# Expert turns: tokens gathered as rows, a last turn without a gather, sums by halves, and three earlier weight splits

## The edit

The gather in the loop now multiplies disp (kept in the reduced format of the fast matmul) by H itself, which GpSimd has split into a high and a low part during the first turn: eight matmuls of 512 columns that give the tokens as rows. ScalarE copies them to xg, and TensorE transposes them inside the last down product, after its first quarter. The gather of the first turn stays as it was. The last turn is taken out of the loop and has no gather; five filler matmuls stand in its place. The final sums go by halves of the width over four PSUM banks, with filler matmuls around them, and each half of X is transposed as soon as both of its tiles are summed. The first piece of the next block is loaded as its ring slots come free and split in the last chunk of the last turn. On the way in, GpSimd splits the first expert piece, before its row power, and VectorE the second. The next block's exponential table is loaded ahead of its first norm.

```diff
+LAST_BANKS = (6, 7, 1, 3)
...
-        disp = scr[:, 4096:4352].rearrange("p (t s) -> p t s", t=T)
+        disp_r = over_scr("disp_r", 4096, [P, T, P])
+        disp = disp_r[:].bitcast(F32)
+        rows_h = nc.alloc_sbuf_tensor_at("rows_h", [P, T, D], F32R, offset=proj_at + 4 * 2048)
+        rows_l = nc.alloc_sbuf_tensor_at("rows_l", [P, T, D], F32R, offset=sm_at)
+        xg = scr[:, 5632:6656]
...
-            done = sp.snap(last * MOE_PIECES + MOE_PIECES)
-            sp.to_reg(done)
-            sp.wait_ge(e_lo, done)
-            freed = range(base - RING, base)
+            for i in range(RING):
+                done = sp.snap(last * MOE_PIECES + (MOE_PIECES - RING + i + 1))
+                sp.to_reg(done)
+                freed[base - RING + i] = done
...
+                if layer == 1:
+                    first, raw = before_moe, raw_of[before_moe - 1] + 1
+                    pool.wait_ge(e_hi, 1)
+                    pool.tensor_tensor(Wl[:, first % SPLITS, :], ring[:, raw % RING, :],
+                                       Wh[:, first % SPLITS, :].bitcast(F32), ALU.subtract).then_inc(first_lo, 1)
                 row_power(0)
             pool.memset(dispT[:].bitcast(F32), 0.0).then_inc(zeroed, 1)
-            second, raw = before_moe + 1, raw_of[before_moe - 1] + 2
-            pool.wait_ge(e_hi, PRIMED)
-            pool.wait_ge(e_lo, 1)
-            pool.wait_ge(router_a, 2)
-            pool.tensor_tensor(Wl[:, second % SPLITS, :], ring[:, raw % RING, :], Wh[:, second % SPLITS, :].bitcast(F32),
-                               ALU.subtract).then_inc(e_lo, 1)
+            pool.wait_ge(e_xg, 2)
+            for t in range(T):
+                pool.tensor_copy(rows_h[:, t, :], H[:, t, :]).then_inc(rows_split, 1)
+            for t in range(T):
+                pool.wait_ge(rows_split, t + 1)
+                pool.tensor_tensor(rows_l[:, t, :], H[:, t, :], rows_h[:, t, :].bitcast(F32),
+                                   ALU.subtract).then_inc(rows_split, 1)
...
+                def gather_rows():
+
+                    for half in range(2):
+                        for t in range(T):
+                            for part_ in (rows_h, rows_l):
+                                mm = pe.matmul(PS[:, 6 + half, :], disp_r[:, t, :],
+                                               part_[:, t, half * 512:half * 512 + 512],
+                                               start=(t == 0 and part_ is rows_h), stop=(t == T - 1 and part_ is rows_l))
+                        mm.then_inc(e_row, 1)
+
+                def turn_gathered(it):
+
+                    for half in range(2):
+                        pe.wait_ge(e_xr, it * 2 + (half + 1))
+                        for i in range(HALF):
+                            k = half * HALF + i
+                            mm = pe.transpose(PS[:, 2 + half, i * P:i * P + P], xg[:, k * P:k * P + P], ident[:])
+                        mm.then_inc(e_gath, 1)
...
+                last = pe.value_load(nit[0:1, 1:2], min_val=EXPERTS - 1, max_val=2 * EXPERTS - 1)
+
+                def idle(n, bank):
+
+                    for k in range(n):
+                        pe.matmul(PS[:, bank, :], xgh[:, k, :], xgh[:, 0:HALF, :].rearrange("p k s -> p (k s)"), start=True,
+                                  stop=True)
+
+                def turn_of_expert(it, more):
...
+                    def down(j, amid=None):
                         pe.wait_ge(e_T, it * J1 + (j + 1))
                         for half in range(2):
                             w = split_slot(part(), 2, D)
                             for i in range(2):
                                 k = 2 * half + i
+                                if k == 1 and amid:
+                                    amid()
...
                     turn_rows(J1 - 1)
-                    pe.wait_ge(e_disp, it + 2)
                     pe.wait_ge(e_dts, it + 1)
                     pe.wait_ge(e_acc, it * 4 + 4)
-                    gather()
-                    down(J1 - 1)
-                pe.wait_ge(e_yl, steps * 2 + 2)
-                pe.wait_ge(e_xg, steps * 2 + 2)
-                for k in range(4):
-                    if k >= 2:
-                        pe.wait_ge(e_acc, steps * 4 + (k - 1))
-                    combine(k)
-                pe.wait_ge(e_acc, steps * 4 + 4)
+                    if more:
+                        pe.wait_ge(e_disp, it + 2)
+                        pe.wait_ge(rows_split, 2 * T)
+                        gather_rows()
+                        down(J1 - 1, lambda: turn_gathered(it))
+                    else:
+                        idle(5, 2)
+                        down(J1 - 1)
+
+                with pe.Fori(0, last) as it:
+                    turn_of_expert(it, True)
+                turn_of_expert(last, False)
+
+                idle(4, 2)
+                for k, (half, t) in enumerate(BY_HALF):
+                    pe.wait_ge(e_yl, last * 2 + (half + 3))
+                    for part_, first in ((yeh, True), (yel, False)):
+                        mm = pe.matmul(PS[:, LAST_BANKS[k], :], dispT[:, t, :], part_[:, half * 512:half * 512 + 512],
+                                       start=first, stop=not first)
+                    mm.then_inc(e_comb, 1)
+                idle(3, 5)
+                for half in range(2):
+                    pe.wait_ge(e_acc, last * 4 + (2 * half + 6))
+                    turn_half(X, half)
+                idle(4, 5)
...
                 if layer == 0:
-                    for half in range(2):
-                        turn_half(X, half)
...
                     split_to(MOE_PIECES)
                     high_turned(J1 - 1)
                     if more:
+                        for half in range(2):
+                            act.wait_ge(e_row, it * 2 + (half + 1))
+                            act.activation(xg[:, half * 512:half * 512 + 512], PS[:, 6 + half, :],
+                                           ACT.Copy).then_inc(e_xr, 1)
                         split_to(MOE_PIECES + 1)
-                    high_rows(it * 2 + 3)
-                    if more:
+                        high_rows(it * 2 + 3)
                         split_to(MOE_PIECES + PRIMED)
+                    else:
+                        past_moe[0] = True
+                        c.piece = before_moe - 1
+                        act.wait_ge(e_down, it * J1 + (J1 + 1))
+                        ahead()
...
+                c.piece = before_moe
...
+                    act.activation(st[:, 0:8], ident[:, 0:8], ACT.Exp)
...
-                dve.wait_ge(e_hi, 1)
-                dve.tensor_tensor(Wl[:, base % SPLITS, :], ring[:, raw % RING, :], Wh[:, base % SPLITS, :].bitcast(F32),
-                                  ALU.subtract).then_inc(e_lo, 1)
+                dve.wait_ge(e_hi, PRIMED)
+                dve.wait_ge(first_lo, 1)
+                dve.tensor_tensor(Wl[:, (base + 1) % SPLITS, :], ring[:, (raw + 1) % RING, :],
+                                  Wh[:, (base + 1) % SPLITS, :].bitcast(F32), ALU.subtract).then_inc(e_lo, PRIMED)
...
                     split_to(MOE_PIECES)
                     low_turned(J1 - 1)
                     if more:
                         split_to(MOE_PIECES + 1)
-                    low_rows(it * 2 + 3)
-                    if more:
+                        low_rows(it * 2 + 3)
                         split_to(MOE_PIECES + PRIMED)
+                    else:
+                        past_moe[0] = True
+                        c.piece = before_moe - 1
+                        ahead()
...
-                for k in range(4):
-                    accumulate(k, last + 1)
+                for k, (half, t) in enumerate(BY_HALF):
+                    dve.wait_ge(e_comb, last * 4 + (k + 5))
+                    add_part(t, half, LAST_BANKS[k], last + 1)
                 dve.wait_ge(e_acc, last * 4 + 8)
-                past_moe[0] = True
+                c.piece = before_moe
...
+                    norm(col2(layer, "attn", 8), BY_HALF[0:2])
                     ahead()
-                    norm(col2(layer, "attn", 8), BY_HALF)
+                    norm(col2(layer, "attn", 8), BY_HALF[2:4])
```

More of the change, by code:

```diff
@@ L123, in build @@
         HTl = sb("HTl", [P, KC, S], F32R)
+        proj_at = nc.sbuf_base
         proj = sb("proj", [P, T, IN2])
@@ L131, in build @@
         far_w = nc.alloc_sbuf_tensor_at("far_w", [P, TAPS, P], F32, offset=ht_at)
+        sm_at = nc.sbuf_base
         SM = sb("SM", [P, 2, 4, S])
@@ L290, in build @@
         e_gath = sem("e_gath")
+        e_row = sem("e_row")
+        e_xr = sem("e_xr")
+        rows_split = sem("rows_split")
+        first_lo = sem("first_lo")
         e_xh = sem("e_xh")
@@ L604, in _ @@
             c = Count()
-            freed = range(0)
+            freed = {}
             users = []
@@ L609, in load @@
                 r = len(users)
-                if r >= RING and r - RING not in freed:
+                if r - RING in freed:
```

(40 more changed lines are left out.)

## The program it belongs to

```python
def moe_swiglu(h, router, wg, wu, wd):
    logits = (xt @ router).astype(jnp.float32)           # xt: 256 tokens x 1024
    top_logit, top_e = lax.top_k(logits, TOP_K)
    gate = jax.nn.softmax(top_logit, axis=-1)
    ...
    def expert_block(args):
        xb, e = args                                     # tokens of one expert
        return swiglu(xb, wg[e], wu[e], wd[e])           # (silu(x wg) * (x wu)) wd, hidden width 3584

    ys = lax.map(expert_block, (xs, blk_e)).reshape(n_slots, d)
    ys = ys * slot_gate[:, None].astype(ys.dtype)
    out = jax.ops.segment_sum(ys, slot_tok, num_segments=n_tok + 1)[:n_tok]
...
            x = x + moe_swiglu(h, moe_router[i], moe_w_gate[i], moe_w_up[i], moe_w_down[i])
```

## Baseline

| | before |
|---|---|
| median of three runs | 2471.08 us |
| profiled execution, its own time | 2471.08 us |
| span of its trace | 2469.4 us |
| TensorE busy | 2405.7 us (97%) |
| VectorE busy | 1786.4 us (72%) |
| ScalarE busy | 1456.6 us (59%) |
| chain that ended last | TensorE 84%, issue 8%, VectorE 5%, ScalarE 3% |
| 600 to 1450 us (expert turns) | 850.00 us: TensorE 850.00, VectorE 761.11, ScalarE 625.71 busy; granted clock 1.00 |
| 570 to 600 us (way in) | 30.00 us: TensorE 25.32 busy; granted clock 0.94 |
| 1574 to 1590 us (way out) | 16.00 us: TensorE 12.48 busy; granted clock 0.89 |

### One profiled run, no edit

One profiled execution on the slowest core, in us unless ns is written; L12 is line 12 of the kernel. 1 busy time (PEld: TensorE's weight loads), 2 busy tenths in 40 slices (PEclk: granted clock), 3 DMA queues, 4 the chain that ended last, 5 costly groups with the idle time before them and its releaser, 6 DMA issues.

```text
span 2469.4 us, 31668 instructions
## 1 busy us (share of the span) xinstructions
PE 2405.7 (97%) x11847; PEld 2006.8 (81%) x11847; DVE 1786.4 (72%) x2264; ACT 1456.6 (59%) x1790; POOL 92.8 (4%) x112
## 2 busy tenths in 40 slices
PE   8999999989999999999999999999999999999998
PEld 6788888877888888888888888788878888887886
DVE  6965445777989888888888888857555465655554
ACT  6544444555777777777777777655544445554443
POOL 0300000300000000000000000000000000000000
PEclk9989999989999999999999999999999999999999
DMA  7225554404999999999999999624535542353551
GB/s 274 102 69 192 197 187 149 162 19 155 370 349 364 351 365 350 366 349 370 344 363 353 362 352 371 238 92 149 188 106 189 189 153 101 139 189 112 192 188 43
DMA packets 244483, 565.22 MB, mean 229 GB/s; under 512 B 8929, under 2 KB 15521, under 8 KB 244385
## 3 DMA queue, kind: packets, MB, share of 16 engines
q1 hardware_dynamic: 244384, 563.90, 64.4%
HBM read 562.82 MB, written 1.05 MB: 228 GB/s over the span
## 4 chain that ended last, share of the span: by engine, by line
PE 84%; issue 8%; DVE 5%; ACT 3%; DMA 0%; POOL 0%; DVEq 0%; POOLq 0%; SPq 0%; ACTq 0%
PE PS L844 24%; PE PS L846 24%; PE PS L845 24%; PE PS L1032 2%; PE PS L997 2%; PE PS L1192 1%; ACT SM L1569 1%; PE PS L916 1%; PE PS L1232 1%; DVE scr L2082 1%; PE PS L1009 1%; PE PS L1200 1%; DVE SM L2103 1%; PE PS L941 1%; PE PS L905 1%
## 5 line engine op out<-in xcount | busy, mean ns | idle before, releaser
L2335 DVE TENSOR_TENSOR Wl<-ring,Wh 128x2048 fp32r<-128x2048 f32 x334 | 760.8, 2292 | 102.0 <-ACT Wh L1694 101.4
L1694 ACT ACTIVATE Wh<-ring 128x2048 fp32r<-128x2048 f32 x334 | 639.4, 1917 | 136.0 <-PE PS L846 136.0
L1937 DVE TENSOR_TENSOR Wl<-ring,Wh 128x2048 fp32r<-128x2048 f32 (+3 forms) x194 | 435.4, 2252 | 285.7 <-ACT Wh L1496 285.5
L1496 ACT ACTIVATE Wh<-ring 128x2048 fp32r<-128x2048 f32 (+3 forms) x194 | 364.9, 1891 | 228.3 <-PE PS L846 228.3
L844 PE MATMUL PS<-Wh,HTh 128*128 128x512 f32 (+3 forms) x1184 | 466.1, 394 | 10.0 <-DVE Wl L1937 7.0
L846 PE MATMUL PS<-Wh,HTl 128*128 128x512 f32 (+3 forms) x1184 | 457.8, 387 | 0.0
L845 PE MATMUL PS<-Wl,HTh 128*128 128x512 f32 (+3 forms) x1184 | 457.6, 386 | 0.0
L844 PE MATMUL PS<-Wh,xgh 128*128 128x512 f32 x896 | 353.5, 395 | 0.2 <-DVE xgl L1944 0.2
L846 PE MATMUL PS<-Wh,xgl 128*128 128x512 f32 x896 | 349.4, 390 | 0.0
L845 PE MATMUL PS<-Wl,xgh 128*128 128x512 f32 x896 | 348.8, 389 | 0.0
L844 PEld LDWEIGHTS PS<-Wh,HTh 128*128 128x128 f32 x1184 | 224.1, 189 | 54.2 <-DVE Wl L1937 7.9
(11 more groups left out here) (305 smaller groups left out, 2610.4 us busy)
## 6 DMA issues: line engine op xcount, KB each, us to landing
ring<-in_moe_w_gate SPq DMA_DIRECT2D x112, 1024.0 KB, 6.6
ring<-in_moe_w_up SPq DMA_DIRECT2D x112, 1024.0 KB, 7.0
ring<-in_moe_w_down SPq DMA_DIRECT2D x112, 1024.0 KB, 6.5
ring<-in_mlp_w SPq DMA_DIRECT2D x64, 1024.0 KB, 5.1
ring<-in_w_in SPq DMA_DIRECT2D x28, 1024.0 KB, 6.0
ring<-in_w_out SPq DMA_DIRECT2D x16, 1024.0 KB, 6.0
ring<-in_cross_wkv SPq DMA_DIRECT2D x16, 1024.0 KB, 12.0
ring<-in_ffn_w_gate SPq DMA_DIRECT2D x14, 1024.0 KB, 5.1
```

Source lines behind the costliest of these rows:

```text
L1496: act.activation(Wh[:, i % SPLITS, 0:n], ring[:, r % RING, 0:n], ACT.Copy).then_inc(w_hi, 1)
L1694: act.activation(Wh[:, (base + i) % SPLITS, :], ring[:, (raw + i) % RING, :], ACT.Copy).then_inc(e_hi, 1)
L1937: dve.tensor_tensor(Wl[:, i % SPLITS, 0:n], ring[:, r % RING, 0:n], Wh[:, i % SPLITS, 0:n].bitcast(F32), ALU.subtract).then_inc(w_lo, 1)
L2335: dve.tensor_tensor(Wl[:, (base + i) % SPLITS, :], ring[:, (raw + i) % RING, :], Wh[:, (base + i) % SPLITS, :].bitcast(F32), ALU.subtract) ...
```

## Forecast, written ahead of the run

TensorE was taken as the bound inside the expert turns; entry 5.1, seven boundaries 2.8, last turn 1.4 and exit 4.5 us saved sum to 13.8 us off, 2457.3 us. Predicted 2457 us, range 2449 to 2466.5.

## Measured

The kernel needs nearly the same time, 0.35% less.

The kernel after the change takes 2461.2 us (median of six runs, 2460.64 to 2462.02), against 2470.69 us before in the same comparison: the ratio is 0.9965, with a 95% interval of 0.9956 to 0.9975. That is 9.5 us less by the medians (8.6 by the ratio); 13.8 had been forecast. The profiled execution took 2461.05 us.

A forecast was written before the change was run, and what follows sets the result against it.

The forecast's parts named there:

- The way in: Entry to the experts: first expert matmul at 589.5 instead of 594.64 us, 5.1 us saved.
- with the split earlier the gather starts after its filler matmuls: Entry: with GpSimd's split earlier, the scaled rows, not the gather, end last; part of the 5.1 us saved.
- The first turn: First expert turn, to the last transposes of its hidden rows: no term in the sum, forecast change 0.
- The seven boundaries: Between turns: 3.5 us of gather replaced by 2.7 us of matmuls and transposes; net 0.4 us, seven times, 2.8 us.
- wait of 0.3: At each turn boundary: the second piece's split moves later behind ScalarE's row copies, a 0.3 us wait.
- The way to the slower side: First pieces 2.5 us late at seven boundaries, VectorE stalled in the norm: near 2483 us; slower by over 0.2%: 0.05.
- The last turn: Last turn: 3.5 us of gather become a 2.1 us wait for the turned rows, 1.4 us saved.
- The way out: Exit to the next block: halves and first piece split earlier, third piece and row scale late; 4.5 us saved.

## Review

### Why the prediction was right in direction and range, and too large in size

The main cause of the measured gain is the way out of the experts. With the whole way out put back as before and all else changed, the kernel took 2466.9 us instead of about 2461.3: 5.6 us of the 8.6 that the change saves beside those runs. In the trace it is 5.30 us up to the second product of the next block and 1.26 us later on. The main cause of the missing 4 us is GpSimd: its work on SBUF held VectorE at two places, which cost 3.4 us on the way in and 3.2 us in the first turn; some 2.5 us of gains that were not forecast made up for part of it. With GpSimd's operation on the way in cut to 32 columns the kernel took 2457.74 us, and with its new work in the first turn left out 2457.75 us.

- **The way in, forecast 5.1 us saved, measured 1.61.** The step that failed is "with the split earlier the gather starts after its filler matmuls". The forecast saw that GpSimd's subtraction holds VectorE, and took moving it for removing it. It runs 4.92 us from 573.55 us on, and VectorE's square of X, both of whose inputs lie in SBUF, took 4.33 us instead of 0.69; the last transposes of X came 2.75 us late. With the operation cut short the first expert matmul came at 589.27 us, where 589.5 had been forecast. With the two splits of the way in put back as before the kernel took some 1.6 us more (2.19 in the trace), so the move was worth about that much. And most of what it gave is not the step that was forecast: the gather starts only 0.38 us sooner, and the other 1.23 us come behind its start, where the granted clock is 1.00 instead of 0.69.
- **The first turn, forecast unchanged, measured 3.18 us longer.** The new split of H into rows on GpSimd had no term in the sum. It meets the weight splits of VectorE, which is busy 761.11 of 850 us in the turns, and three of them took 3.13, 4.49 and 3.17 us instead of 2.3. With the split of H left out the first turn took 113.90 us, as before the change.
- **The rule behind both.** The Trainium skill, "SBUF — State Buffer", section "SBUF: two separate sides", states that a VectorE instruction with two SBUF inputs and a GpSimd instruction that reads SBUF lock each other out of a shared pair of ports, and that the one that starts first has the pair for the whole of its instruction while the other is fully blocked. By that rule, the trace agrees: in the first turn each engine's operation starts in effect when the other's ends (VectorE's at 599.44, 603.85 and 608.27 us, GpSimd's at 601.70 and 606.11), and the sums into X, one of whose inputs is in PSUM, ran at their usual 0.70 us beside GpSimd. Operations with two SBUF inputs were not the only ones held: before the change, the two that write the 0/1 matrix, each from one SBUF tensor and a scalar for each partition, took 4.24 us beside GpSimd's subtraction, and 0.48 us after the change with GpSimd idle.
- **The seven boundaries, forecast 2.8 us saved, measured 3.25.** The size was near by luck. A gather of 3.5 us less 2.7 for its successor less a wait of 0.3 is 0.5 us a boundary, 3.5 in all, where the forecast had 0.4 and 2.8; and the terms came out otherwise. No wait of 0.3 us appeared: the second piece of the next turn was just in time, and ScalarE's copies were short enough. The rows and their transposes cost about 0.3 us more than forecast instead. The way to the slower side had two parts: late first pieces at every boundary, which did not come about, and a stall of VectorE in the norm, which did and was named there without a term in the sum.
- **The last turn, forecast 1.4 us saved, measured 1.47.** Right: TensorE waits for the turned rows, 0.69 us behind the fillers.
- **The way out, forecast 4.5 us saved, measured 5.30, and 1.26 more later.** Up to the next block's first matmul it is 4.53 us, and 0.77 in its first product. Halves and order of work did what was said in part: with the filler matmuls left out, so that the waits show, TensorE waited 1.41 us for the low part instead of 2.01, and 0.81 us for the norm instead of 2.89; the early split of the next block's first piece is worth 0.9 us of this, as with it late again the way out took 18.45 us instead of 17.53. Two things were left out. The granted clock, 0.60 in the sums and 0.58 in the next product before, stayed at 1.00; by the start times of the matmuls some 1.4 us of the gain in the sums went with it, an estimate, so that the forecast, which had no term for the clock, was near partly by luck. The filler matmuls did not keep it up: it stayed at 1.00 without them (2461.49 us). That the shorter waits did is likely and was not run alone; with the whole way out put back, waits of 2.01 and 2.89 us were back and the clock was 0.61 and 0.62 in the same two stretches. And the early load of the exponential's table removed a 1.21 us wait of TensorE ahead of the next block's first softmax; the load was in the diff and not in the sum. With the way out put back, the load too, that wait was there again with 1.22 us.

### What to carry to other kernels

Before work is given to GpSimd, look at what VectorE does in the same stretch. Here an operation with both inputs in SBUF, and one that writes SBUF from one SBUF tensor and a scalar, waited for GpSimd's whole instruction, and moving the instruction earlier only chose another victim. Place it beside VectorE work that reads PSUM, which ran at its usual time here; cutting it into short pieces is another way, which no run here tried. And when a stage's order is changed, read its waits for the clock and for table loads as well as for the data: here those two gave part of the gain, and neither stood in the forecast.

### What was not expected of the hardware

- Blocking is mutual and lasts to the end of the other's instruction: GpSimd's subtraction of 1024 columns took 4.44 us in the first turn beside VectorE's splits, nearly as long as that of 2048 columns on the way in (4.92 us), where it came first.
- Idle stretches of TensorE of up to 1.41 us on the way out left the granted clock at 1.00, with nothing to fill them; before the change it was 0.60 in the stretch behind an idle 2.01 us and 0.58 behind 2.89 us. The length of the wait alone does not decide: behind an idle 2.75 us on the way in after the change it was 0.61 (579.70 to 583.00 us), and behind 2.72 us at the same place, in the run with the way out put back, 1.00 (578.50 to 581.80 us).
- An exponential's table load of 1.28 us on ScalarE was a wait of 1.21 us on TensorE; with the load made early the wait was gone and no new one showed.
